# First modulation rows made in 128 copies by TensorE, K and V copied first in each tile, and the Fourier stage's modulation columns made as rows and transposed

## The chip, the cores and the metric

The kernel runs on one core of one Trainium2 chip. The metric is the device time of one execution in microseconds; a kernel's time is the median of several executions. PE is the matrix engine (TensorE), ACT is ScalarE, DVE is VectorE, POOL is GpSimd, and SP only issues DMAs here. All engines run their own instruction lists and meet at semaphores.

## The reference

A two-layer trunk for 1024 latent tokens and 256 context tokens, 1024 wide, all in float32. Layer 0 mixes tokens by windowed attention with rotary positions, layer 1 by a 2-D Fourier transform; each is followed by a mixture of 64 experts. Before each mixer the tokens are normalised and modulated by vectors that depend on the conditioning alone.

```python
def modulate(x, shift, scale):
    return (_normalize(x, MOD_EPS) * (1.0 + scale) + shift)
...
    for i in range(DEPTH):
        mod = silu_c @ w_ada[i] + b_ada[i]
        sh1, sc1, g1, sh2, sc2, g2 = [m[:, None, :] for m in jnp.split(mod, 6, axis=-1)]
        csh1, csc1, cg1, csh2, csc2, cg2 = jnp.split(silu_cc @ w_ada[i] + b_ada[i], 6, axis=-1)
        u = modulate(x, sh1, sc1)
        if kind == 0:
            uc = modulate(h, csh1, csc1)
            y, yc = attention_mixer(u, uc, attn_w_qkv[j], attn_w_o[j], attn_sinks[j], cos, sin, update_ctx)
        else:
            y = fourier_mixer(u, fnet_w[j])
        x = post_norm(x, g1 * y, ln_g[i, 0], ln_b[i, 0])
        f = moe_ffn(modulate(x, sh2, sc2), ...)
        x = post_norm(x, g2 * f, ln_g[i, 1], ln_b[i, 1])
```

So each layer needs six vectors of 1024 from a 1024 x 6144 matrix, and shift and scale are then used with all 128 tokens of a tile, which stand in the 128 partitions.

## The kernel before

The program is a chain of stages with a barrier between them: QKV (`project_qkv`, 0 to 279 us), attention, mixing and router, experts, then for layer 1 the Fourier stage (`fourier`, 1727 to 1858 us), mixing and router, experts, end. Two stages are touched.

**The QKV stage.** Tiles of 128 tokens: two of the context (CT = 2), then eight of x. First comes the modulation of layer 0 that every later step needs: shift and scale of the first norm, for the x tokens and for the context tokens. SP loads the first 2048 columns of `w_ada` in eight slices of 1 MB into the space of `w_q`, four at a time. PE multiplies each slice (L577) with the conditioning vector, so that a row of 2048 numbers lies as four pieces of 512 in partitions 0, 32, 64 and 96 of one PSUM bank (`acc[0]` for x, `acc[1]` for the context); the bias is added last by one-row products (L583). ACT copies both banks to `stage` (L533), writes the rows to memory (`mod_scratch`, `modc_scratch`, L537), and loads each back as 128 equal rows, 1 MB each, into `modc` and `mod` (L539, L540). DVE adds 1 to the scale (L450).

The tiles then run as a pipeline, step s of N + 2 = 12 steps. DVE normalises and modulates tile s into `u` (L263 to L276; POOL makes the root, L281). PE multiplies tile s - 1 with `w_kv` and, for x tiles, `w_q` (L611) into three banks `psQ`, transposes `u` of tile s (L618) into `psT`, and transposes the rotated Q and K of tile s - 2 (L629, L631) into `psqT` and `pskT`. ACT copies, in this order, `uT` of tile s (L550), V (L555), Q (L558) and K (L559) of tile s - 1, then `qT` (L566). PE's next product with `w_kv` waits for `qk_done`, the last of these copies, and for `uT_done`. DVE rotates Q and K (L466 to L477) and copies `kT` (L515). In the free time DVE also adds up the rest of the modulation: 80 slices of 512 KB (`later`, five slots: three in `ada_w`, two in `cx` once the context is used) are multiplied and accumulated at fixed places, up to ten a step (L500). SP issues their loads as slots come free. `w_q` can be loaded only when the first eight slices have been used.

**The Fourier stage.** It starts with the end of layer 0: for each of 8 tiles PE adds up the experts' outputs from memory (`total(i)`, L1977, into the one pair of banks `psY`), DVE joins them with x and normalises (L288 to L1859, POOL makes the root, L1807), ACT makes mean, square sum and the normalised `u` of the same tile (L1913 to L1924, root on POOL, L1812 and L1814), DVE folds pairs of tiles (L1843), PE transposes the folded tile (`turn`, L2005), ACT copies it (L1929), PE multiplies it with the feature table (L2016), ACT copies the features (L1934). POOL takes, for tile i, first the root of `u` of tile i - 1, then the root of the norm of tile i.

Layer 1's first shift and scale are wanted here as columns (one number per partition, `shiftL`, `scaleT`), since they act on transposed data; the other vectors as rows. The partial sums of the modulation lie in memory as 128 partitions x 2048 per third (`acc_dram`), and have to be added over the partitions. Columns: 16 pairs of one-column products, data stationary, ones moving (L1985, L1986). Rows: `rows(q)` (L1995, L1998) into a bank, in four 32-partition strips. On ACT, `columns()` copies both columns and scales the feature table by `scaleT` (L1887 to L1891, `featS`); `rows(q)` copies the row and writes it to memory, `spread(q)` loads it in 128 copies. PE's list is written out by hand:

```python
total(0); columns(); total(1); rows(1); total(2); rows(2)
for i in range(2, NT): total(i + 1); turn(i - 2); features(i - 3)
```

and ACT's is `columns()`, then per tile i: `mean(i)`, `spread`, `turned(i - 2)`, `rows(i)` for i = 1 and 2, `normal(i)`, `features(i - 3)`.

## Time and profile before

| what | us |
|---|---|
| median of 3 runs | 3095.84 (3094.52 to 3099.37) |
| the profiled execution, own time | 3098.88 |
| its span in the trace | 3096.9 |
| QKV stage | 0 to 279 |
| Fourier stage | 1727 to 1858 |
| busy in the span: PE / DVE / ACT / POOL | 92% / 52% / 21% / 16% |

The page shows a program with little slack on PE. A timeline row gives start and duration in us, the engine, the line, the operation with what it writes and reads, how many instructions were merged, and in brackets how long the engine had been idle before and what ended that. [...]

### The profile page before, as it was taken

The numbers are of one execution on the slowest core, as the hardware profiler recorded it, in microseconds if no ns is written. First come the engines' busy times: TensorE is split into PE (matmuls) and PEld (weight loads), VectorE is DVE, ScalarE is ACT, GpSimd is POOL, SyncE is SP. The second block draws the span as 40 slices with busy tenths as digits, with TensorE's granted clock in tenths as the row PEclk, the third lists the DMA queues.
The fourth block names the chain that finished last, engine by engine and source line by source line (L and its number), as shares of the span: only waits on it lengthen the run. The fifth ranks groups of instructions, "written<-read, shape, count | busy, mean of one in ns | idle before, by whom it ended". The sixth has DMA issues, their size and how long they took to land. (4 is left out here: it accounts for less than half of the span.)

```text
span 3096.9 us, 40772 instructions
## 1 busy us (share of the span) xinstructions
PE 2845.7 (92%) x15266; PEld 1384.1 (45%) x15267; DVE 1610.1 (52%) x3256; ACT 645.7 (21%) x1161; POOL 502.0 (16%) x396
## 2 busy tenths in 40 slices
PE   5998999999799999999999588997999999999983
PEld 2444666544344444444443364443434444444430
DVE  3885555466545454545453355564544545454536
ACT  0112555201111121212121240011111111111110
POOL 0000000111022222222221111101222222222211
PEclk8999999999899999999999699998999999999996
DMA  9676300201499999999997522017999999998964
GB/s 351 234 257 179 145 15 15 74 28 41 183 337 345 315 299 323 313 336 334 309 315 246 188 101 81 27 48 277 317 309 329 303 349 325 311 320 259 355 202 176
DMA packets 147387, 717.87 MB, mean 232 GB/s; under 512 B 16485, under 2 KB 21989, under 8 KB 94711
## 3 DMA queue, kind: packets, MB, share of 16 engines
q1 hardware_dynamic: 104250, 556.89, 47.1%
q0 software_dynamic: 42336, 154.16, 20.1%
q10 hardware_dynamic: 608, 4.23, 0.3%
q8 instruction: 123, 2.02, 0.3%
q14 instruction: 70, 0.57, 0.1%
HBM read 600.35 MB, written 114.86 MB: 231 GB/s over the span
## 5 line engine op out<-in xcount | busy, mean ns | idle before, releaser
L1577 PE MATMUL exG<-ring,xT 128*32 128x512 f32 (+2 forms) x4448 | 1010.6, 596 | 8.6 <-DMA ring<-in_exp_w_up_dram 6.7
L1577 PEld LDWEIGHTS exG<-ring,xT 128*32 128x32 f32 (+2 forms) x4448 | 377.5, 138 | 623.2 <-issue 618.6
L1412 DVE COPY xT<-exX 128x512 f32<-128x512 f32 x146 | 101.0, 691 | 864.9 <-PE exX L1565 864.9
L1607 PE MATMUL exD<-ring,ex_hT 128*32 128x512 f32 (+2 forms) x2224 | 520.9, 598 | 1.4 <-ACT ex_hT L1515 1.4
L1359 POOL DMA_INDIRECT y_scratch<-ex_y,idx_out x144 | 239.1, 1660 | 559.9 <-DMA y_scratch<-ex_y,idx_out 344.5
L1348 POOL DMA_INDIRECT xg<-u_scratch,idx x146 | 145.4, 996 | 849.5 <-DVEq L1407 843.1
L1607 PEld LDWEIGHTS exD<-ring,ex_hT 128*32 128x32 f32 (+2 forms) x2224 | 181.1, 137 | 224.1 <-issue 222.2
L1418 DVE RECIPROCAL ex_e<-ex_e 128x256 f32<-128x256 f32 x144 | 252.4, 1753 | 5.0
L1520 ACT ACTIVATE ex_y<-exD,w_all 128x1024 f32<-128x1024 f32 x144 | 160.4, 1114 | 432.7 <-PE exD L1607 421.4
L1515 ACT ACTIVATE ex_hT<-exH 128x256 f32<-128x256 f32 x144 | 55.2, 383 | 878.1 <-PE exH L1595 878.1
L1384 DVE TENSOR_TENSOR hot<-place,slots 128x1024 bf16<-128x1024 f32 (+3 forms) x198 | 176.5, 915 | 4.8 <-PEq L237 3.9
L1565 PE MATMUL exX<-ident,xg 128*128 128x128 f32 x1168 | 153.2, 275 | 20.5 <-DMA xg<-u_scratch,idx 20.5
L281 POOL TENSOR_TENSOR rstd<-var,halves 128x1 f32<-128x1 f32 x50 | 74.4, 1488 | 559.5 <-DVE var L267 559.5
L727 DVE TENSOR_REDUCE mx<-pair 128x2 f32<-128x1280 f32 x64 | 95.5, 1491 | 125.5 <-PE pair L839 125.5
L1565 PEld LDWEIGHTS exX<-ident,xg 128*128 128x128 f32 x1168 | 133.7, 142 | 22.8 <-DMA xg<-u_scratch,idx 20.6
L1172 PE MATMUL mixY<-w_fnet,fT 128*128 128x512 f32 x256 | 117.7, 620 | 6.0 <-PEq L237 4.6
L1172 PE MATMUL mixY<-w_o,oT 128*128 128x512 f32 x256 | 113.4, 602 | 3.1 <-PEq L237 1.7
L1505 ACT ACTIVATE xT<-exX 128x512 f32<-128x512 f32 x146 | 87.2, 597 | 126.4 <-PE exX L1565 126.4
L1193 PE MATMUL mixG<-sh_gate_up,u2T 128*128 128x512 f32 x256 | 112.6, 593 | 0.0
L611 PE MATMUL psQ<-w_q,uT 128*128 128x512 f32 x256 | 111.2, 592 | 0.0
L785 ACT ACTIVATE prob<-pair,nm 128x640 f32<-128x640 f32 x128 | 100.0, 791 | 12.9 <-DVE nm L732 12.9
L1421 DVE TENSOR_TENSOR ex_h<-ex_e,exG 128x256 f32<-128x256 f32 x144 | 89.0, 618 | 4.9
(358 smaller groups left out, 2971.0 us busy)
## 6 DMA issues: line engine op xcount, KB each, us to landing
ring<-in_exp_w_gate_dram SPq DMA_DIRECT2D x130, 1024.0 KB
ring<-in_exp_w_up_dram SPq DMA_DIRECT2D x130, 1024.0 KB
ring<-in_exp_w_down_dram SPq DMA_DIRECT2D x130, 1024.0 KB, 7.6
ada_w<-in_w_ada_dram SPq DMA_DIRECT2D x48, 512.0 KB, 5.9
cx<-in_w_ada_dram SPq DMA_DIRECT2D x32, 512.0 KB, 4.7
y_scratch<-logits SPq DMA_DIRECT2D x4, 2304.0 KB, 13.9
w_q<-in_w_ada_dram SPq DMA_DIRECT2D x8, 1024.0 KB, 8.1
u_scratch<-u SPq DMA_DIRECT2D x16, 512.0 KB, 2.6
```

What stands on the lines that cost most here:

```text
L611: last = pe.matmul(psQ[:, c], uT[:, k], cols, start=k == 0, stop=k == KT - 1)
L1172: last = pe.matmul(psY[:, c], src[:, k, t * P:(t + 1) * P], w[:, k, c * 512:(c + 1) * 512], start=k == 0, stop=k == KT - 1)
L1193: last = pe.matmul(psG[:], uT[:, t % DEEP, k], wgu[:, k], start=k == 0, stop=k == KT - 1)
L1348: pool.indirect_dma_start(out=xg[:, par], out_offset=None, in_=u_dram, in_offset=bass.IndirectOffsetOnAxis(ap=idx[:, par:par + 1], axis=0) ...
L1359: pool.indirect_dma_start(out=y_dram[layer], out_offset=bass.IndirectOffsetOnAxis(ap=idx_out[:, par:par + 1], axis=0), in_=yo[:, par], in_ ...
L1384: last = dve.tensor_tensor(hot[:, par, :, at:at + n], place[:, :, r:r + 1].to_broadcast([P, NT, n]), slots[:, start:start + n].unsqueeze(1 ...
L1412: dve.tensor_copy(xT[:, par, 0:KT // 2], psX[:, 0:KT // 2]).then_inc(xT_d, 1)
L1418: link(dve.reciprocal(e[:], e[:]))
L1520: act.activation(yo[:, par], psD[:].rearrange("p a b -> p (a b)"), ACT.Copy, scale=w_all[:, ds(b, 1)]).then_inc(y_done, 1)
L1565: last = pe.transpose(psX[:, k], xg[:, par, k * P:(k + 1) * P], ident[:])
L1577: last = pe.matmul(psG[par][p:p + m], xT[:, par, k, p:p + m], ring[:, s % RING, 0:2, k * FF:(k + 1) * FF], start=k == 0, stop=k == KT - 1)
L1607: last = pe.matmul(psD[p:p + m, c], hT[:, k * P + p:k * P + p + m], ring[:, s % RING, 2, k * D + c * 512:k * D + (c + 1) * 512], start=k = ...
```

## The change

Three edits.

1. In the QKV stage the bias products go first and the weight products end the accumulation. The row does not pass through memory any more. From `stage`, where it lies in partitions 0, 32, 64 and 96, PE multiplies each piece (one row of 512) with a row of 128 ones in the same partition, each into its own bank (`quarters`: the three of `psQ`, and `pskT`), so that all 128 partitions hold it. Context first (n = 0), then x (n = 1). ACT copies the shift half from PSUM, DVE adds 1 to the scale half while it copies it. The x rows follow after u of context tile 0.
2. In each step ACT copies V and K of the tile before first, then `uT`, then Q. `qk_done` is divided into `kv_done`, on which PE's next K/V product waits, and `qk_done`, on which only its Q product and the rotation wait.
3. In the Fourier stage all three thirds are made by `rows(q)`. The first one, shift and scale, is copied by ACT and then transposed by PE in four 128 x 128 pieces; the columns are picked out of partitions 0, 32, 64 and 96. `columns()` stands behind `total(2)` on PE and behind `mean(1)` on ACT; `rows(1)` and `rows(2)` move into steps 3 and 4, `spread` to step 6.

PE at the start of the program, before; `psqT` is where the modulation is accumulated, `t_3` holds the bias, `psT` is the transposed tile:

```order
L577 MATMUL psqT<-w_q,cond_rows 32x512 x64
L583 MATMUL psqT<-t_3,ones 32x512 x8
L618 MATMUL psT<-ident,u 128x128 x8
L611 MATMUL psQ<-w_kv,uT 128x512 x8
L618 MATMUL psT<-ident,u 128x128 x8
```

and in the changed kernel:

```order
L583 MATMUL psqT<-t_3,ones 32x512 x8
L589 MATMUL psqT<-w_q,cond_rows 32x512 x64
L598 MATMUL psQ<-qk,ones 128x512 x3
L598 MATMUL pskT<-qk,ones 128x512
L598 MATMUL psQ<-qk,ones 128x512 x3
L598 MATMUL pskT<-qk,ones 128x512
L636 MATMUL psT<-ident,u 128x128 x8
L629 MATMUL psQ<-w_kv,uT 128x512 x8
```

The bias moved in front of the weights, and eight one-row products (L598, from `stage` in `qk`) stand between them and the first transposes.

ACT in the QKV stage around one x tile in the middle, before (`uT`, V, Q, K, `qT`):

```order
L550 ACTIVATE uT<-psT 128x1024
L555 ACTIVATE v<-psQ 128x256
L558 ACTIVATE qk<-psQ 128x1024
L559 ACTIVATE qk<-psQ 128x256
L566 ACTIVATE qT<-psqT 128x1024
```

and in the changed kernel:

```order
L558 ACTIVATE v<-psQ 128x256
L560 ACTIVATE qk<-psQ 128x256
L564 ACTIVATE uT<-psT 128x1024
L566 ACTIVATE qk<-psQ 128x1024
L573 ACTIVATE qT<-psqT 128x1024
```

V and K moved in front of `uT`, Q behind it.

ACT at the head of the Fourier stage, before (the columns and the feature table, tile 0, tile 1 up to its row copy):

```order
L1887 ACTIVATE f_shift<-f_banks 128x8
L1888 ACTIVATE f_scale<-f_banks,ones 128x8
L1891 ACTIVATE feat_scaled<-feat,f_scale 128x256 x8
L1913 ACTIVATE w_fnet,u_sum<-x 128x1024
L1915 ACTIVATE u_nmean<-u_sum 128x1
L1917 ACTIVATE w_fnet,u_ss<-x,u_nmean 128x1024
L1922 ACTIVATE u_shift<-u_nmean,u_rstd 128x1
L1924 ACTIVATE w_fnet<-x,u_shift,u_rstd 128x1024
```

and in the changed kernel tile 1, behind the same five rows of tile 0:

```order
L1937 ACTIVATE w_fnet,u_sum<-x 128x1024
L1939 ACTIVATE u_nmean<-u_sum 128x1
L1941 ACTIVATE w_fnet,u_ss<-x,u_nmean 128x1024
L1908 ACTIVATE f_shift<-f_banks 128x8
L1909 ACTIVATE f_scale<-f_banks,ones 128x8
L1912 ACTIVATE feat_scaled<-feat,f_scale 128x256 x8
L1946 ACTIVATE u_shift<-u_nmean,u_rstd 128x1
L1948 ACTIVATE w_fnet<-x,u_shift,u_rstd 128x1024
```

The columns and the eight table copies moved from before tile 0 to between the square sum and the normalised `u` of tile 1.

The diff, cut to its core:

```diff
+        quarters = [psQ[:, 0], psQ[:, 1], psQ[:, 2], flat2(pskT[:])]
...
+                def scales(n, to):
+                    dve.wait_ge(spread_mm, n + 1)
+                    for j in range(2):
+                        dve.tensor_scalar(to[:, D + j * CHUNK:D + (j + 1) * CHUNK], quarters[2 + j], 1.0, None, ALU.add).then_inc(scale_done, 1)
+                    dve.wait_ge(scale_done, 2 * n + 2)
                 def vectors(s):
 
-                    if s in (0, CT):
-                        sc = modc[:, D:] if s < CT else scale1
-                        dve.wait_ge(m_in[s < CT], 16)
-                        link(dve.tensor_scalar(sc, sc, 1.0, None, ALU.add))
+                    if s == 0:
+                        scales(0, modc[:])
+                        dve.wait_ge(shift_done, 1)
+                    if s == CT:
+                        dve.wait_ge(shift_done, 2)
+                        dve.wait_ge(scale_done, 4)
...
+                    dve.wait_ge(kv_done, s + 1)
+                    dve.wait_ge(qk_done, t + 1)
...
+                    if s == 0:
+                        scales(1, mod[:, 0:2 * D])
...
-                act.wait_ge(round_done, 1)
-                for i in range(2):
+                act.wait_ge(early_mm, KT)
+                for n, i in enumerate((1, 0)):
                     act.activation(stage[:, i], acc[i], ACT.Copy).then_inc(staged, 1)
-                act.wait_ge(staged, 2)
-                kept = [mod_dram, modc_dram]
-                for i in (1, 0):
-                    act.dma_start(kept[i].rearrange("o (j c) -> (o j) c", c=CHUNK), stage[0:P:B, i]).then_inc(m_out, 16)
-                act.wait_ge(m_out, 32)
-                act.dma_start(modc[:], modc_dram.to_broadcast([P, WIDE])).then_inc(m_in[1], 16)
-                act.dma_start(mod[:, 0:WIDE], mod_dram.to_broadcast([P, WIDE])).then_inc(m_in[0], 16)
+                for n, to in enumerate((modc[:, 0:D], mod[:, 0:D])):
+                    act.wait_ge(spread_mm, n + 1)
+                    act.activation(to, flat2(psQ[:, 0:2]), ACT.Copy).then_inc(shift_done, 1)
...
-                    if s < N:
-                        act.wait_ge(uT_mm, s + 1)
-                        after(act, mm_done, s, 1)
-                        act.activation(uT[:], psT[:], ACT.Copy).then_inc(uT_done, 1)
                     if 0 <= s - 1 < N:
                         is_ctx = s - 1 < CT
                         act.wait_ge(mm_done, s)
                         slot = s - 1 + NT + 2 if is_ctx else s - 1 - CT + 1
                         act.activation(v[:, slot], psQ[:, 2, KVW:], ACT.Copy)
                         after(act, rope_done, s - 1, 1)
-                        if not is_ctx:
-                            act.activation(qk[:, 0:QW], psQ[:, 0:2].rearrange("p a b -> p (a b)"), ACT.Copy)
-                        act.activation(qk[:, QW:], psQ[:, 2, 0:KVW], ACT.Copy).then_inc(qk_done, 1)
+                        act.activation(qk[:, QW:], psQ[:, 2, 0:KVW], ACT.Copy).then_inc(kv_done, 1)
+                    if s < N:
+                        act.wait_ge(uT_mm, s + 1)
+                        after(act, mm_done, s, 1)
+                        act.activation(uT[:], psT[:], ACT.Copy).then_inc(uT_done, 1)
+                    if CT <= s - 1 < N:
+                        act.activation(qk[:, 0:QW], psQ[:, 0:2].rearrange("p a b -> p (a b)"), ACT.Copy).then_inc(qk_done, 1)
...
+                pe.wait_ge(b_in, 16)
+                for i in (1, 0):
+                    for j in range(QUAD):
+                        pe.matmul(acc[i][j * B:(j + 1) * B], ones[0:1, 0:B], bias[0:1, j * CHUNK:(j + 1) * CHUNK],
+                                  start=True, stop=False)
                 for k in range(KT):
                     pe.wait_ge(early_in[k % len(early)], 16 * (k // len(early) + 1))
                     for i in (1, 0):
                         for j in range(QUAD):
                             last = pe.matmul(acc[i][j * B:(j + 1) * B], rows[:, i, k, :],
-                                             early[k % len(early)][:, j * CHUNK:(j + 1) * CHUNK], start=k == 0, stop=False)
+                                             early[k % len(early)][:, j * CHUNK:(j + 1) * CHUNK], start=False, stop=k == KT - 1)
                     last.then_inc(early_mm, 1)
-                pe.wait_ge(b_in, 16)
-                for i in (1, 0):
+                for n, i in enumerate((1, 0)):
+                    pe.wait_ge(staged, n + 1)
+                    if n:
+                        pe.wait_ge(shift_done, 1)
+                        pe.wait_ge(scale_done, 2)
                     for j in range(QUAD):
-                        last = pe.matmul(acc[i][j * B:(j + 1) * B], ones[0:1, 0:B], bias[0:1, j * CHUNK:(j + 1) * CHUNK],
-                                         start=False, stop=True)
-                last.then_inc(round_done, 1)
+                        last = pe.matmul(quarters[j], ones[j * B:j * B + 1, :], stage[j * B:j * B + 1, i], start=True, stop=True)
+                    last.then_inc(spread_mm, 1)
...
+                            pe.wait_ge(shift_done, 2)
+                            pe.wait_ge(scale_done, 4)
...
-                        after(pe, qk_done, s - 1, 1)
+                        after(pe, kv_done, s - 1, 1)
                         for c in (2,) if is_ctx else (2, 0, 1):
+                            if c == 0 and s - 1 > CT:
+                                pe.wait_ge(qk_done, s - 1 - CT)
...
+        psC = banks[:, 4].rearrange("p (c q) -> p c q", q=P)
         psT = banks[:, 2:4].rearrange("p a (k c) -> p (a k) c", c=P)
-        rowacc = [banks[:, 7], banks[:, 6]]
+        rowacc = [banks[:, 6], banks[:, 7], banks[:, 6]]
...
-                    act.activation(shiftL[:], psM[:, 0:KT], ACT.Copy, scale=float(SEQ))
-                    act.activation(scaleT[:], psM[:, KT:], ACT.Identity, bias=ones[:, 0:1]).then_inc(col_done, 1)
+                    at = psC[:, :, 0:P:B].rearrange("p c j -> p j c")
+                    act.activation(shiftL[:].rearrange("p (j c) -> p j c", j=2), at[:, 0:2], ACT.Copy, scale=float(SEQ))
+                    act.activation(scaleT[:].rearrange("p (j c) -> p j c", j=2), at[:, 2:4], ACT.Identity, bias=ones[:, 0:1]).then_inc(col_done, 1)
...
+                    if q == 0:
+                        act.activation(first, rowacc[0], ACT.Copy).then_inc(staged, 1)
+                        return
...
-                columns()
+                rows(0)
                 for i in range(NT):
                     if i < NT - 1:
                         mean(i)
-                    if i == 2:
+                    if i == 1:
+                        columns()
+                    if i == 6:
                         spread(1)
-                    if i == 3:
                         spread(2)
                     if i >= 2:
                         turned(i - 2)
-                    if i in (1, 2):
-                        rows(i)
                     if i < NT - 1:
                         normal(i)
                     if i >= 3:
                         features(i - 3)
+                    if i in (3, 4):
+                        rows(i - 2)
...
-                    pe.wait_ge(acc_in[0], 16)
-                    pe.wait_ge(b_in, 16)
-                    for b in range(2 * KT):
-                        pe.matmul(psM[:, b:b + 1], mod[:, b * P:(b + 1) * P], ones[:, 0:1], start=True, stop=False)
-                        last = pe.matmul(psM[:, b:b + 1], bias[0:1, b * P:(b + 1) * P], ones[0:1, 0:1], start=False, stop=True)
+                    pe.wait_ge(staged, 1)
+                    for c in range(QUAD):
+                        last = pe.transpose(psC[:, c], first[:, c * P:(c + 1) * P], ident[:])
...
+                total(1)
+                rows(0)
+                total(2)
                 columns()
-                total(1)
-                rows(1)
-                total(2)
-                rows(2)
                 for i in range(2, NT):
                     if i + 1 < NT:
                         total(i + 1)
                     turn(i - 2)
+                    if i in (3, 4):
+                        rows(i - 2)
```

## Rows read from the trace of the kernel before

**Rows 1.** The page, busy us (share of the span) xinstructions

```profile
PE 2845.7 (92%) x15266; PEld 1384.1 (45%) x15267; DVE 1610.1 (52%) x3256; ACT 645.7 (21%) x1161; POOL 502.0 (16%) x396
```

**Rows 2.** Timeline of the start: start us, us, engine, line, operation, idle before and releaser

```profile
25.73 1.92 PE L577 MATMUL psqT<-w_q,cond_rows 128*32 128x512 f32 x16 [2.05 <-DMA w_q<-in_w_ada_dram]
...
29.57 1.09 ACT L533 ACTIVATE qk<-psqT 128x512 f32<-128x512 f32 x2 [26.18 <-PE psqT L583]
...
30.11 0.15 DVE L267 TENSOR_SCALAR var<-mean_var 128x1 f32<-128x1 f32 x1
...
44.63 0.69 DVE L450 TENSOR_SCALAR modc<-modc 128x1024 f32<-128x1024 f32 x1 [14.37 <-DMA modc<-modc_scratch]
...
48.12 1.94 PE L618 MATMUL psT<-ident,u 128*128 128x128 f32 x8 [18.62 <-DVE u L276]
...
51.17 9.19 PE L611 MATMUL psQ<-w_kv,uT 128*128 128x512 f32 x16 [1.11 <-ACT uT L550]
```

**Rows 3.** Timeline of the QKV stage: what stands around the gap before K/V

```profile
62.99 7.10 PE L611 MATMUL psQ<-w_kv,uT 128*128 128x512 f32 x16 [1.76 <-ACT qk L559]
...
97.11 7.10 PE L611 MATMUL psQ<-w_kv,uT 128*128 128x512 f32 x16 [2.24 <-ACT qk L559]
...
143.24 1.02 ACT L550 ACTIVATE uT<-psT 128x1024 f32<-128x1024 f32 x1 [20.98 <-PE psT L618]
...
144.55 0.69 DVE L515 COPY kT<-pskT 128x512 f32<-128x512 f32 x1 [1.52 <-PE pskT L631]
...
145.77 1.49 DVE L466 TENSOR_TENSOR t<-qk,rope 128x1280 f32<-128x1280 f32 x1 [0.52 <-ACT qk L559]
...
145.88 7.10 PE L611 MATMUL psQ<-w_kv,uT 128*128 128x512 f32 x16 [1.36 <-ACT qk L559]
...
168.94 0.69 DVE L515 COPY kT<-pskT 128x512 f32<-128x512 f32 x1 [1.52 <-PE pskT L631]
```

**Rows 4.** Timeline of the Fourier stage's head

```profile
1740.70 0.58 PE L1985 MATMUL f_banks<-ones,mod 128*128 128x1 f32 x2 [4.79 <-DMA mod<-acc_scratch]
...
1756.66 0.58 PE L1986 MATMUL f_banks<-ones,f_feat 1*128 1x1 f32 x2
...
1762.36 1.06 PE L1998 MATMUL f_banks<-f_feat,ones 1*32 1x512 f32 x8
...
1757.71 3.30 ACT L1891 ACTIVATE feat_scaled<-feat,f_scale 128x256 f32<-128x256 f32 x8
...
1760.97 1.22 DVE L288 TENSOR_TENSOR fT<-f_banks,fT 128x1024 f32<-128x1024 f32 x1 [17.67 <-PE f_banks L1977]
...
1768.24 1.22 DVE L288 TENSOR_TENSOR fT<-f_banks,fT 128x1024 f32<-128x1024 f32 x1
...
1774.17 1.23 DVE L1843 TENSOR_TENSOR w_fnet<-w_fnet 128x1024 f32<-128x1024 f32 x1 [0.51 <-ACT w_fnet L1924]
...
1792.81 1.22 DVE L288 TENSOR_TENSOR fT<-f_banks,fT 128x1024 f32<-128x1024 f32 x1 [0.37 <-PE f_banks L1977]
```

**Rows 5.** Timeline, attention: the scores of one pair of heads

```profile
294.13 0.92 PE L834 MATMUL pair<-kT,qT_in 64*128 64x384 f32 x4
```

**Rows 6.** Stretches: us, busy us of PE, PEld, DVE, ACT, POOL, granted clock, DMA share, GB/s

```profile
31.00:32.00 1.00, 0.00 (x0) 0.00 (x0) 0.00 (x0) 0.00 (x0) 0.00 (x0) 0.72 1.07 397
```

**Rows 7.** DMA issues, us to landing; last line: the first twelve slices in ada_w

```profile
w_kv<-in_attn_w_qkv_dram SPq DMA_DIRECT2D x1, 2048.0 KB, 16.3
w_q<-in_attn_w_qkv_dram SPq DMA_DIRECT2D x1, 2048.0 KB, 24.2
DMA to landing us min/median/max: 3.6/6.0/13.6
```

**Rows 8.** Timeline, u of x tile 1: DVE makes it, PE takes it

```profile
82.94 1.28 DVE L276 SCALAR_TENSOR_TENSOR u<-u,rstd,mod 128x1024 f32<-128x1024 f32 x1 [0.52 <-POOL rstd L281]
...
93.40 1.04 PE L618 MATMUL psT<-ident,u 128*128 128x128 f32 x8
```

**Rows 9.** DMA issue of y tile 1

```profile
fT<-y_scratch SPq DMA_DIRECT2D x1, 1024.0 KB, 9.1
```

32 lines of the change are left out of this document (16 added, 16 removed).

## The prediction, made before the changed kernel was run

> **What bounds the kernel now.** The page's busy shares come first: PE is busy in 92% of the span [rows 1]. A cut therefore pays only where PE waits, or where work stands in front of PE. The change touches two such stretches, the QKV stage (0 to 279 us) and the head of the Fourier stage (1727 to 1822 us), so I read the timeline of each, engine by engine.
>
> In the first stretch the chain is visible row by row [rows 2]. The last of 64 modulation matmuls ends at 27.65 (25.73 + 1.92). The bias matmuls follow, ACT copies at 29.57, and the rows go out to memory and come back as 128 copies. DVE gets the first at 44.63, PE transposes at 48.12 and multiplies at 51.17. PE is empty for 18.6 us of this. From then on PE is the pace: one x tile each 24.38 us, with one gap per tile, between pskT (ends 144.5) and the next K/V matmul (145.88, 1.36 idle), while ACT works off uT, V, Q and K in that order [rows 3].
>
> In the Fourier stage DVE is the pace later (about 8 us a tile: 24.6 for three, 1768.24 to 1792.81), but its second tile starts at 1760.97, since PE spends 1740.70 to 1757.2 on 64 records for one-column products and only then adds up tile 1 [rows 4]. [...]
>
> **Part 1, the start.** Times are those of the profile of before.
> - The bias matmuls move ahead of the first weights. They run while PE would wait for w_ada. The first 16 records after an idle start run at half rate, so they end near 8.3 instead of the first slice's 6.9, but the later slices are paced by their transfers, and the last one is again done at 27.65. ACT copies from 27.7 instead of 29.57: 1.9 us. If this cover failed, 1.4 us would come back.
> - One copy takes 0.55 (1.09 for two), so the context row is staged at 28.3.
> - The spread is four products of one row by 512 columns, 128 output rows wide, each from another 32-row strip and into another bank. No such row exists in before. Lower bound: one product's time, 0.89 (7.10 for eight [rows 3]). Upper bound: four in series, 3.5. The nearest row is the pair of heads in the attention stage, which lie in different 64-row halves: four records of 384 columns take 0.92, where two such products in series would take 1.3 (0.89 x 384/512 each) [rows 5]. So strips overlap, and I take 1.0: done at 29.4.
> - [...] No row of before shows four strips, so the rival below keeps its chance.
> - DVE is not ready before 30.26 in any case, when the statistics of the context tile end [rows 2]. It then adds 1 to the scale out of PSUM, two pieces of 128x512. A PSUM copy of that size takes 0.69 [rows 3], with overlap 1.3 for both, against 0.69 for the whole in SBUF [rows 2]: plus 0.6. Done at 31.6. ACT moves the shift beside it (1.0).
> - From the end of the scale (45.32) to the transposes (48.12) before took 2.8: transposes now at 34.4, K/V at 37.5 instead of 51.17. **Gain 13.7.** [...]
> - PE's clock: it had fallen to half by 32 [rows 6], 2 us after PE stopped, and I leave it as slow as before in the first K/V product.
> - What is late next: w_kv landed at 33.9 (issued 17.61, 16.3 to land), early enough [rows 7]. The second half of w_q is needed at 57.7 and landed by 56.4 at the latest (issue over at 32.2, 24.2 to land); 2 MB of broadcast are gone before it, some 5 us at the 400 GB/s of that stretch [rows 6]. The slices for DVE are late: they are issued from 50.6 on and the slowest took 13.6 [rows 7], so about 64, or 59 without those 2 MB, and DVE now wants the first at 53. DVE stalls 6 us. Its u for x tile 1 was done at 84.2, 9 us before PE took it at 93.40 [rows 8], and is then still 3 us ahead. So this costs nothing, but it takes most of the cover.
>
> **Part 2, K and V first.** V, then K are copied as soon as the matmuls end (before uT can start, 0.7 after 142.3), then uT, then Q under PE's next K/V product. PE then waits for uT (ends 144.26) or for its own pskT (144.4, since successive records overlap by 0.15). Start 144.4 for 145.88: 1.5 on six tiles, 9.0. On the two tiles behind context tiles uT is the limit: 62.35 for 62.99, 0.64 twice. On the first x tile 95.55 for 97.11: 1.56. **Gain 11.8** [rows 3]. The new wait before the Q product (qk_done) is met 6 us early. DVE's rotation gets Q at 145.2 instead of 145.77, so its own 0.52 wait goes as well: its cycle without waits is 24.39 - 1.52 - 0.5 = 22.35, PE's new cycle 22.9. DVE has 0.5 us left per tile; that is the thinnest cover of the forecast.
>
> **Part 3, Fourier.** Tile 1 of y landed at 1737.5 (issued 1728.41, 9.1 to land [rows 9]). PE sums it at once: 3.7 at half clock, to 1741.2. [...] DVE starts tile 1 when tile 0 is out, 1743.3 (1760.97 less the 17.67 idle), instead of 1760.97: 17.6. What comes back:
> - [...] POOL takes u's root before tile 1's own, so tile 1 ends 0.35 late; DVE starts tile 2 at 1751.0 instead of 1768.24.
> - The feature scaling, 3.7 (3.30 and two small ones), now stands between mean and normal of tile 1 on ACT, where a row copy and a DMA issue of 1.6 stood. The fold on DVE, 5.93 after the start of tile 2 before, comes at 8.0: 2.1.
> - rows(1) and rows(2) move into PE's loop, once 3.4 at half clock and once 2.1. After them stand the feature products and the sum for DVE's next tile, which was already 0.37 late at 1792.81. [...] Bounds: 0 and 5.5.
> The 16 column products become four transposes of 1.1 in all under DVE. **Gain 17.6 - 0.35 - 2.1 - 2.3 = 12.9.**
>
> **Sum.** 13.7 + 11.8 + 12.9 = 38.4. The profiled run took 3098.88 (span 3096.9, 2.0 around it), 3.0 above the median, so I subtract from the median: 3095.84 - 38.4 = 3057.4. Everything between and after the two stretches is only moved.
>
> **Rivals.**
> - Four strips in series. For it: no row shows four. Against: the heads. The spread ends at 31.9, the second occupies PE from 33.2 to 36.7 (40.2 at half clock), in front of the transposes: 2.3 to 5.8 lost, 3059.7 to 3063.2. Chance 0.12.
> - DVE sets the pace of the QKV stage. For it: 0.5 us of margin, late first slices. 0.5 to 1 us on 7 tiles: 3061 to 3064.5. Chance 0.12.
> - The rows in the Fourier loop cost their full time, twice over what I book: 3060.5 to 3064. Chance 0.12.
> - [...] Chance 0.07.
> - Slower than before: the weight slices cannot follow. 80 slices pass a ring of five. Needed is one per 2.29 us; one slot turns in landing time plus 1.28. The ring sets the pace from a landing of 10.2 us; the median is 6.0 and the longest of the first twelve 13.6. At 13.6 for all, 238 us instead of 176: 3119. It makes the kernel slower than before from 12.1 us on. Chance 0.02.
> - The change does not shorten the gap (PE finds the next wait where the old one was): 3066 to 3069, that is without the 9 to 11.8. Chance 0.02.
>
> **How the numbers follow.** The forecast itself, 3054 to 3061, has 0.55. The range 3052 to 3065 takes in the first four rivals and leaves out the last two and a little of each tail. 0.2% is 6.2 us, about what a measurement can tell. Every case but one is faster by more: faster 0.97, same 0.01, slower 0.02.
>
> **What would show it.** Transposes of tile 0 near 34.4 and K/V near 37.5; four spread records overlapping; K/V starts 22.9 apart; DVE still waiting for pskT, and not PE for u; DVE's second Fourier tile at 17.6 less than before relative to the first; a fold wait of about 2.6 in tile 2. Wrong would be: PE waits for u or kr on x tiles, spread records in series, or a Fourier loop longer than 8 us per tile.

## The result, and the profile after

| | kernel before | changed kernel |
|---|---|---|
| median, us | 3095.68 (3094.52 to 3099.37, 4 runs) | 3061.81 (3057.43 to 3063.01, 4 runs) |
| profiled execution, own time | 3098.88 | 3061.07 |
| its span in the trace | 3096.9 | 3059.2 |

The ratio of the two is 0.9886, 95% interval 0.9869 to 0.9903: the changed kernel is faster by 33.9 us of the medians. Two later measurements on other chips gave 0.9882 (0.9866 to 0.9898) and 0.9890 (0.9871 to 0.9909), that is 37.2 and 36.3 us. The forecast was 38.4 us and 3057.4.

The spans differ by 37.7 us. I cut both at the same events: the first attention product ends the QKV stage, the first DMA issue for y begins the Fourier stage, the eighth join of a tile on DVE ends its paced part, and the first product of the next mixing stage follows.

| stretch | before | after | gained |
|---|---|---|---|
| start to the second tile's transposes | 60.20 | 48.51 | 11.7 |
| from there to the first attention product | 224.82 | 213.02 | 11.8 |
| to the first DMA issue of the Fourier stage (untouched) | 1441.98 | 1444.23 | -2.25 |
| to the eighth join | 81.64 | 65.20 | 16.4 |
| to the mixing stage | 64.14 | 64.15 | 0.0 |
| to the end (untouched) | 1224.12 | 1224.09 | 0.0 |

So the two stages gave 39.9 us, and 2.25 of that are hidden by a stretch that the change does not touch (in other traces of this study it took 1441.2 to 1446.6, whatever the kernel). One trace is one execution: two later ones of the same changed kernel, set against the same trace of before, gave 25.2 + 16.4 = 41.6 and 25.2 + 11.3 = 36.5 us in the two stages. The sections on the clock say where they differ.

The page of the changed kernel, busy time by engine. Beside [rows 1], PE lost 10 us of work and has 93% for 92%. PEld counts LDWEIGHTS records, 15239 beside the 15238 MATMUL records of PE:

```profile
PE 2835.9 (93%) x15238; PEld 1368.2 (45%) x15239; DVE 1611.6 (53%) x3258; ACT 649.9 (21%) x1164; POOL 502.5 (16%) x396
```

**The start.** Timeline of the changed kernel, PE, then DVE and ACT (start us, us, engine, line, operation, idle before and releaser):

```profile
4.66 3.63 PE L583 MATMUL psqT<-t,ones 1*32 1x512 f32 x16 [4.66 <-DVE cond_rows L438]
...
27.07 1.92 PE L589 MATMUL psqT<-w_q,cond_rows 128*32 128x512 f32 x16 [0.97 <-DMA w_q<-in_w_ada_dram]
29.71 0.71 PE L598 MATMUL psQ<-qk,ones 1*128 1x512 f32 x3 [0.72 <-ACT qk L544]
29.73 0.69 PE L598 MATMUL pskT<-qk,ones 1*128 1x512 f32 x1
30.25 0.60 PE L598 MATMUL psQ<-qk,ones 1*128 1x512 f32 x3
30.27 0.59 PE L598 MATMUL pskT<-qk,ones 1*128 1x512 f32 x1
...
35.56 1.94 PE L636 MATMUL psT<-ident,u 128*128 128x128 f32 x8 [1.50 <-DVE u L274]
38.61 10.06 PE L629 MATMUL psQ<-w_kv,uT 128*128 128x512 f32 x16 [1.11 <-ACT uT L564]
48.51 1.04 PE L636 MATMUL psT<-ident,u 128*128 128x128 f32 x8
```

```profile
29.74 0.69 DVE L261 BATCH_NORM_STATS2 bn<-cx 128x6 f32<-128x512 f32 x1 [19.24 <-DMA cx<-in_ctx_dram]
...
31.49 0.68 DVE L448 TENSOR_SCALAR modc<-psQ 128x512 f32<-128x512 f32 x1
```

These answer to [rows 2]. The weights end at 28.99 (27.65 before). Each of the four spread products is two records, as the eight K/V products are x16; a transpose is one (eight are x8). The first ones of all four (three into `psQ`, one into `pskT`) run from 29.71 on, the second ones from 30.25, and all are done at 30.87: 1.16 us, beside one another. DVE begins with the context tile at 29.74 (28.43 before), scales right behind its statistics at 31.49, for 44.63, and the wait of PE for `u` is 1.50 for 18.62. Transposes at 35.56, K/V at 38.61: both 12.56 earlier. The first K/V product then takes 10.06 where it took 9.19, so that 11.7 are left at the second tile. The granted clock was 0.50 at the first transposes (35.50 to 37.50, 1.94 for eight) and 1.00 at the second ones (48.51 to 49.55, 1.04 for eight); "half clock" below is a granted 0.50.

**K and V first.** Timeline around a K/V product in the middle of the stage, by engine; it answers to [rows 3]:

```profile
126.39 0.39 ACT L558 ACTIVATE v<-psQ 128x256 f32<-128x256 f32 x1 [19.12 <-PE psQ L629]
126.68 0.38 ACT L560 ACTIVATE qk<-psQ 128x256 f32<-128x256 f32 x1
127.27 1.03 ACT L564 ACTIVATE uT<-psT 128x1024 f32<-128x1024 f32 x1 [0.21 <-PE psT L636]
128.19 1.02 ACT L566 ACTIVATE qk<-psQ 128x1024 f32<-128x1024 f32 x1
```

```profile
127.94 0.60 PE L649 MATMUL pskT<-ident,kr 128*128 128x128 f32 x4
128.38 4.10 PE L629 MATMUL psQ<-w_kv,uT 128*128 128x512 f32 x9
```

The K/V product starts at 128.38 without a bracket, so PE did not wait (the row is cut where the window ends; the whole product takes 7.11). The releasers of PE's waits (all of the QKV stage: waited for, us in total, times, longest) no longer name the copy of Q and K:

```profile
PE psQ L629 <- ACT uT L564: 3.6, 4, 1.1
```

In the kernel before, the same view has this row:

```profile
PE psQ L611 <- ACT qk L559: 13.5, 9, 2.2
```

**Fourier.** Timeline of the head, PE, ACT and DVE; it answers to [rows 4]:

```profile
1719.47 1.54 PE L2021 MATMUL f_banks<-mod,ones 128*32 128x512 f32 x8
...
1746.82 1.07 PE L2021 MATMUL f_banks<-mod,ones 128*32 128x512 f32 x8
```

```profile
1731.73 3.30 ACT L1912 ACTIVATE feat_scaled<-feat,f_scale 128x256 f32<-128x256 f32 x8
```

```profile
1714.26 1.23 DVE L286 TENSOR_TENSOR fT<-f_banks,fT 128x1024 f32<-128x1024 f32 x1 [7.61 <-PE f_banks L2002]
1721.56 1.22 DVE L286 TENSOR_TENSOR fT<-f_banks,fT 128x1024 f32<-128x1024 f32 x1
...
1736.59 1.23 DVE L1863 TENSOR_TENSOR w_fnet<-w_fnet 128x1024 f32<-128x1024 f32 x1 [2.35 <-ACT w_fnet L1948]
...
1763.04 1.23 DVE L286 TENSOR_TENSOR fT<-f_banks,fT 128x1024 f32<-128x1024 f32 x1 [0.27 <-PE f_banks L2002]
```

DVE's second tile comes 7.30 after its first, with no wait; the 17.67 us of [rows 4] are gone. The first fold waits 2.35 for `u` of tile 1, which stands behind the feature table on ACT. The first eight records of `rows(1)` (1746.82) take 1.07 at a granted clock of 1.00, and DVE waits only 0.27 for PE afterwards.

### The profile page after: what moved, and what is told of

It reads as the page before. It is cut to its first block and busy times, and to the rows that moved or that the text cites. A ratio compares the mean times of both kernels' runs of the same rounds, so it can differ in the third digit from the quotient of the medians.

```text
span 3059.2 us, 40722 instructions
## 1 busy us (share of the span) xinstructions
PE 2835.9 (93%) x15238; PEld 1368.2 (45%) x15239; DVE 1611.6 (53%) x3258; ACT 649.9 (21%) x1164; POOL 502.5 (16%) x396
```

## The experiments

### Each part alone

**Theory.** The three parts act in places that do not touch, and their gains add. **Rival.** A later wait swallows part of what an earlier edit frees, so that the parts alone give more than together.

`start_only`: the start as changed, the old order of ACT's copies, the old Fourier stage. The edit that differs from the changed kernel:

```diff
+                    if s < N:
+                        act.activation(uT[:], psT[:], ACT.Copy).then_inc(uT_done, 1)
...
+                        if not is_ctx:
+                            act.activation(qk[:, 0:QW], psQ[:, 0:2].rearrange("p a b -> p (a b)"), ACT.Copy)
                         act.activation(qk[:, QW:], psQ[:, 2, 0:KVW], ACT.Copy).then_inc(kv_done, 1)
-                    if s < N:
-                        act.activation(uT[:], psT[:], ACT.Copy).then_inc(uT_done, 1)
-                    if CT <= s - 1 < N:
-                        act.activation(qk[:, 0:QW], psQ[:, 0:2].rearrange("p a b -> p (a b)"), ACT.Copy).then_inc(qk_done, 1)
```

> The kernel before with the first part alone: bias first, rows spread by PE, no way through memory. ACT's order and the Fourier stage are those of before. Theory A (each part moves only what follows it, and the parts add up): K/V of context tile 0 starts at 38.6 instead of 51.2, the second transposes 11.7 us earlier than before, and the whole program 11.7 us shorter, 3084. Rival B (the stages that follow, above all the experts, give back 4 to 5 us of any shift): the same landmarks, but the program only 7 to 8 us shorter.

`kv_only`: the kernel before, with the new order of copies and the two semaphores. On ACT:

```diff
-                    if s < N:
-                        act.activation(uT[:], psT[:], ACT.Copy).then_inc(uT_done, 1)
...
-                        if not is_ctx:
-                            act.activation(qk[:, 0:QW], psQ[:, 0:2].rearrange("p a b -> p (a b)"), ACT.Copy)
-                        act.activation(qk[:, QW:], psQ[:, 2, 0:KVW], ACT.Copy).then_inc(qk_done, 1)
+                        act.activation(qk[:, QW:], psQ[:, 2, 0:KVW], ACT.Copy).then_inc(kv_done, 1)
+                    if s < N:
+                        act.activation(uT[:], psT[:], ACT.Copy).then_inc(uT_done, 1)
+                    if CT <= s - 1 < N:
+                        act.activation(qk[:, 0:QW], psQ[:, 0:2].rearrange("p a b -> p (a b)"), ACT.Copy).then_inc(qk_done, 1)
```

> The kernel before with the second part alone: V and K copied before uT, Q after it, with the divided semaphore. Theory A: the gaps before K/V shrink by 0.64 twice, 1.56 once and 1.5 six times, 11.8 us, so 3084; x tiles 22.86 apart instead of 24.38. Rival B: 7 to 8 us in the program. Rival C (DVE had slack here only because the start was slow or quick): the tiles are more than 23 us apart.

`fourier_only`: the kernel before, with the whole new function `fourier`. On PE:

```diff
-                columns()
                 total(1)
-                rows(1)
+                rows(0)
                 total(2)
-                rows(2)
+                columns()
                 for i in range(2, NT):
                     if i + 1 < NT:
                         total(i + 1)
                     turn(i - 2)
+                    if i in (3, 4):
+                        rows(i - 2)
```

> The kernel before with the third part alone. Theory A: DVE's last tile of the stage starts 16.4 us earlier, counted from the stage's first load, and the program is 16.4 us shorter, 3079. My forecast of 12.9 for this part would give 3083. Rival B: 4 us less than the landmark says.

`after_again`: the changed kernel, on the same chip.

> The changed kernel once more, to see its time with more executions than the four there are. The landmarks of its trace say 11.7 + 11.9 + 16.4 = 40 us, the median of four said 33.9. Theory A: the true difference is 36 to 40 and the rest is the spread of single executions, 3056 to 3060. Rival B: 34 again, 3062, and the three parts alone add up to the same 34.

The kernel before had a median of 3096.94 there (10 runs).

| kernel | median, us | ratio (95%) | gain of medians | gain in the trace |
|---|---|---|---|---|
| start_only | 3084.10 | 0.9957 (0.9943 to 0.9971) | 12.8 | 11.7 at the second tile, 9.9 at the first attention product |
| kv_only | 3086.05 | 0.9962 (0.9949 to 0.9975) | 10.9 | 12.0 at the first attention product |
| fourier_only | 3084.64 | 0.9962 (0.9949 to 0.9976) | 12.3 | 16.2 at the eighth join |
| after_again | 3059.74 | 0.9882 (0.9866 to 0.9898) | 37.2 | 25.2 and 16.4 |

The parts sum to 36.0, together they give 37.2: within the intervals, which are some 4 us to either side for each part, they add, and the rival finds no support. Behind the Fourier stage nothing was given back either (the last two rows of the table of stretches). The combined kernel and `start_only` came in where theory A had them (3056 to 3060, and 3084), `kv_only` 2 us above its 3084.

`fourier_only` missed theory A: 3079 expected, 3084.64 measured. Its median gain, 12.3, is 3.9 below the 16.2 of its own trace, which is rival B by the number, and near the 12.9 of the prediction. The profiled execution, 3081.42, was the fastest of its five. What the other four did differently has no trace; a fall of PE's clock in the loop, shown below in other executions at 3.3 to 4.5 us, would cost about as much, but here it stays open.

Another number asks for a reading: `start_only` loses 1.8 between the second tile and the end of its stage. Its product with `w_kv` for the second x tile, behind a gap of 2.24 that the old order of copies leaves, takes 8.80 for 7.10, because the granted clock fell (timeline of PE; then stretches: us, busy us of PE, PEld, DVE, ACT, POOL, granted clock, DMA share, GB/s):

```profile
85.38 8.80 PE L626 MATMUL psQ<-w_kv,uT 128*128 128x512 f32 x16 [2.24 <-ACT qk L565]
```

```profile
86.00:88.00 2.00, 2.00 (x4) 0.69 (x3) 2.00 (x5) 0.00 (x0) 0.00 (x0) 0.50 0.32 131
```

So a gap of 2.24 us cost 3.9 in this execution. The kernel before has the same gap at the same product ([rows 3], 97.11: idle 2.24, then 7.10) and kept its clock (granted 1.00 from 97 to 104).

### Where the bias belongs

The prediction booked 1.9 us for the bias in front. **Theory A:** the bias products, at half rate from 4.66 to 8.3, free the first slice late, and every later transfer into that space is late with it. **Theory B:** the late end of the weights has another cause.

`bias_gap` puts the bias just before the last slice:

```diff
-                pe.wait_ge(b_in, 16)
-                for i in (1, 0):
-                    for j in range(QUAD):
-                        pe.matmul(acc[i][j * B:(j + 1) * B], ones[0:1, 0:B], bias[0:1, j * CHUNK:(j + 1) * CHUNK],
-                                  start=True, stop=False)
                 for k in range(KT):
+                    if k == 7:
+                        pe.wait_ge(b_in, 16)
+                        for i in (1, 0):
+                            for j in range(QUAD):
+                                pe.matmul(acc[i][j * B:(j + 1) * B], ones[0:1, 0:B], bias[0:1, j * CHUNK:(j + 1) * CHUNK],
+                                          start=False, stop=False)
```

> The changed kernel, with the eight bias products issued right before the last weight slice's products (k == 7) instead of before the first one's; nothing else moves. In the changed kernel the last weight product ended at 28.99, in the kernel before at 27.65. Theory A (the bias products in front run at half rate from 4.66 to 8.3, so the first slice is freed late and every later transfer into its slot is late as well): without them the last weight product ends near 27.7; DVE then becomes the limit with its statistics at 30.3, transposes of context tile 0 start at 34.4 instead of 35.56, and everything after is 1.1 to 1.2 us earlier (first attention matmul near 260.4, if the clock does not differ). Theory B (the late end has another cause, such as the transfer of the bias or of conditioning rows sharing the queues): the last weight product stays at 29.0 plus up to 1.1 for the bias products in the way, and the transposes at 35.5 or later.

`bias_last` puts it behind all weights, and ACT waits for it:

```diff
-                act.wait_ge(early_mm, KT)
+                act.wait_ge(bias_mm, 1)
...
-                        pe.matmul(acc[i][j * B:(j + 1) * B], ones[0:1, 0:B], bias[0:1, j * CHUNK:(j + 1) * CHUNK],
-                                  start=True, stop=False)
                 for k in range(KT):
...
+                        last = pe.matmul(acc[i][j * B:(j + 1) * B], ones[0:1, 0:B], bias[0:1, j * CHUNK:(j + 1) * CHUNK],
+                                  start=False, stop=True)
+                last.then_inc(bias_mm, 1)
```

> The changed kernel, with the eight bias products behind all weight products as in the kernel before, and ACT's copy waiting for them; the rest of the start as changed. Theory A: the last weight product ends at 27.65 again, the bias ends and ACT copies at 29.57 (it was 29.06 with the bias first, 29.57 before), the spread ends near 31.4, the transposes of context tile 0 start near 36.0 (35.56 with the bias first), so moving the bias first was worth only 0.5 us, not the 1.9 that the prediction booked. Theory B (the bias products in front are not what delays the slices): the last weight product ends at 29.0 and ACT copies at 30.9, transposes at 37.4.

SP's issues of the eight slices, first of the kernel before, then of the changed one. The last four wait for a slot that PE has freed, so the row's length shows when that was:

```profile
2.00 14.58 SPq L374 DMA_DIRECT2D w_q<-in_w_ada_dram  x8
```

```profile
2.00 16.45 SPq L373 DMA_DIRECT2D w_q<-in_w_ada_dram  x8
```

PE in `bias_gap`, then DVE:

```profile
23.75 1.92 PE L585 MATMUL psqT<-t,ones 1*32 1x512 f32 x16
...
34.05 1.94 PE L637 MATMUL psT<-ident,u 128*128 128x128 f32 x8 [0.55 <-DVE u L274]
```

```profile
28.24 0.69 DVE L261 BATCH_NORM_STATS2 bn<-cx 128x6 f32<-128x512 f32 x1 [17.81 <-DMA cx<-in_ctx_dram]
```

PE in `bias_last`, then DVE:

```profile
27.47 1.92 PE L590 MATMUL psqT<-t,ones 1*32 1x512 f32 x16
...
35.77 1.94 PE L637 MATMUL psT<-ident,u 128*128 128x128 f32 x8 [0.56 <-DVE u L274]
```

```profile
31.69 0.69 DVE L448 TENSOR_SCALAR modc<-psQ 128x512 f32<-128x512 f32 x1 [1.52 <-PE pskT L599]
```

Theory A holds. The first 16 records of the program, whatever they were, took longer than the same ones later: the bias 3.63 in front (1.05 each) and 1.92 in `bias_gap` (0.59 each), the first weights of the kernel before 1.06 each, where they took 0.59 later. The fifth slice, the first that needs a freed slot, was issued at 11.92 in the changed kernel and at 10.60 in `bias_gap`; over all traces at 11.5 to 12.2 with the bias in front (eight) and at 10.4 to 10.6 without it there (six). In `bias_gap` the bias runs where PE would wait for the last slice, the weights end at 27.57, and the transposes start at 34.05 for 35.56: 1.5 us. In `bias_last` the weights end at 27.5 too, the bias costs its 1.9 behind them, DVE waits 1.52 for the spread, and the transposes start at 35.77: the bias in front is worth 0.2 us, not 1.9. Each of the two is a single execution; the transposes of the changed kernel's own start lie between 35.24 and 36.45 in five traces, so the gain of `bias_gap` (1.2 to 2.4) is clear of that, and the 0.2 can't be told from nothing. The traces also show which engine the late transfers hit: in the changed kernel the context tile lands late as well (SP issues it behind the slices; DVE begins with it at 29.74, in `bias_gap` at 28.24), and DVE's statistics, not PE's spread, then end last. In `after_again` and `after_third` the two end within 0.2 of each other, with the spread last. Over all traces of the study the weights ended at 28.7 to 29.9 with the bias in front (eight) and at 27.3 to 28.3 without it there (six, the kernel before among them).

### Do four strips overlap?

`series` prices the rival: all four products of a spread read the piece in partition 0. The second to fourth quarters of the rows are replaced by the first, so its later stages compute with other numbers (its span is 3299.9), and only its start is read.

```diff
-                        last = pe.matmul(quarters[j], ones[j * B:j * B + 1, :], stage[j * B:j * B + 1, i], start=True, stop=True)
+                        last = pe.matmul(quarters[j], ones[0:1, :], stage[0:1, i], start=True, stop=True)
```

> The changed kernel, but all four products of a spread read the row piece in partition 0 instead of those in partitions 0, 32, 64 and 96; so the second to fourth quarter of shift and scale hold the first quarter's values (part of the computation is replaced), with the same number, size and order of operations. It prices the rival of the prediction in which the four strips do not overlap. Theory A (products in distinct 32-row strips run side by side, 1.16 us for four in the changed kernel; in the same strip they run one after another): the first spread takes 3.5 us (4 x 0.89) instead of 1.16, and the second spread 3.5 to 7, in front of the transposes of tile 0. The transposes start 2.3 us later for the first spread (37.9), and up to 3.5 more if the second one still runs then. Theory B (the 1.16 us come from something else, such as the single row that is contracted): the spread takes 1.16 here too and nothing moves.

PE in `series`:

```profile
29.82 2.84 PE L598 MATMUL psQ<-qk,ones 1*128 1x512 f32 x6 [0.72 <-ACT qk L544]
32.50 1.02 PE L598 MATMUL pskT<-qk,ones 1*128 1x512 f32 x2
34.99 5.45 PE L598 MATMUL psQ<-qk,ones 1*128 1x512 f32 x6 [1.47 <-DVE modc L448]
40.24 1.91 PE L598 MATMUL pskT<-qk,ones 1*128 1x512 f32 x2
42.08 1.97 PE L636 MATMUL psT<-ident,u 128*128 128x128 f32 x8
```

The first spread takes 3.70 (29.82 to 33.52) for 1.16, both at a granted clock of 1.00, the second 7.16 at half clock (0.50 from 35.00 to 42.10), and the transposes start at 42.08, 6.5 later. So it is the four strips that make 1.16 us, 3.2 times faster than in series.

### The clock in the start

`warm` adds products of ones with ones into the bank that the transposes overwrite, behind each spread:

```diff
                     last.then_inc(spread_mm, 1)
+                    for k in range(8 if n == 0 else 6):
+                        pe.matmul(psT[:, k], ones[:], ones[:], start=True, stop=True)
```

> The changed kernel, plus eight products of ones with ones (128x128 each) into the bank psT behind the first spread and six behind the second; they are overwritten by the transposes and not read. [...] Theory A (the idle stretch sets the clock): the granted clock stays at 1.00 from 31 to 48, the eight transposes of tile 0 take 1.04 instead of 1.94, the first K/V product 7.1 instead of 10.06, and the second tile's transposes (48.5 in the changed kernel) start 3 to 4 us earlier, less 0 to 1 for the added products in front of the first transposes. Theory B (the fall was decided by the idle time before, during the transfers of the slices): the clock falls at about the same time in spite of them, the first K/V product takes 9 to 10, and all is equal or up to 1 us later.

The stretch from 34 to 35, first of the changed kernel, then of `warm` (columns as above):

```profile
34.00:35.00 1.00, 0.06 (x4) 0.00 (x0) 0.96 (x2) 0.89 (x1) 0.00 (x0) 0.65 1.01 403
```

```profile
34.00:35.00 1.00, 1.00 (x11) 1.00 (x11) 1.00 (x1) 0.91 (x1) 0.00 (x0) 1.00 1.03 410
```

PE in `warm`:

```profile
35.33 1.07 PE L638 MATMUL psT<-ident,u 128*128 128x128 f32 x8
37.50 7.13 PE L631 MATMUL psQ<-w_kv,uT 128*128 128x512 f32 x16 [1.11 <-ACT uT L564]
44.48 1.04 PE L638 MATMUL psT<-ident,u 128*128 128x128 f32 x8
```

The 0.65 of the changed kernel is the mean of a stretch between 1.00 (33 to 34) and 0.50 (35.50 to 37.50). Theory A: the clock stays at 1.00, the transposes take 1.07 for 1.94 and the product 7.13 for 10.06; the second tile comes at 44.48 for 48.51, and the first attention product at 257.54 for 261.53. All 4.0 us last to the end of the stage. But the trace that this is set against has the slowest first K/V product of the five with the same start. The traces, in us:

| trace | weights end | transposes, tile 0 | first K/V takes | second tile | first attention product |
|---|---|---|---|---|---|
| changed kernel, first | 28.99 | 35.56 | 10.06 | 48.51 | 261.53 |
| `after_again` | 29.38 | 35.38 | 8.53 | 46.80 | 259.80 |
| `after_third` | 29.24 | 35.24 | 8.79 | 46.91 | 259.82 |
| `cols_later` | 28.90 | 35.50 | 9.56 | 47.96 | 261.02 |
| `rows_head` | 29.85 | 36.45 | 9.36 | 48.70 | 261.61 |
| `bias_gap` | 27.57 | 34.05 | 9.12 | 46.06 | 258.99 |
| `warm` | 28.71 | 35.33 | 7.13 | 44.48 | 257.54 |
| `all_four` (below) | 28.33 | 34.62 | 7.13 | 43.74 | 256.71 |

The first five rows have the same code in this stage. Against them `warm` is worth 2.3 to 4.1 us at its end. The two kernels with the added products are the only ones of the study whose first K/V product took 7.13. The time of the one execution of `warm` was 3059.62, only 1.5 below the profiled run of the changed kernel. The trace says where the rest went: 3.8 were lost in the Fourier stage and 2.4 in the stretch before it, and 3.7 came back behind it, all in places that the edit does not touch.

### The clock in the Fourier stage

`warm` and `bias_last` show what the changed kernel's first trace does not. Their Fourier stages took 69.0 and 68.9 to the eighth join, for 65.2. Timeline of `bias_last`, PE and DVE, and a stretch of it:

```profile
1747.22 1.60 PE L2022 MATMUL f_banks<-mod,ones 128*32 128x512 f32 x8
1748.75 1.93 PE L2025 MATMUL f_banks<-f_feat,ones 1*32 1x512 f32 x8
1750.61 5.60 PE L2043 MATMUL f_banks<-feat_scaled,w_fnet 128*128 128x256 f32 x16
```

```profile
1758.20 1.23 DVE L286 TENSOR_TENSOR fT<-f_banks,fT 128x1024 f32<-128x1024 f32 x1 [2.94 <-PE f_banks L2003]
```

```profile
1749.72:1751.72 2.00, 2.00 (x11) 0.93 (x4) 1.90 (x6) 1.93 (x5) 0.78 (x3) 0.50 0.00 0
```

The granted clock was 0.63 in the first eight records of `rows(1)` and 0.50 in the others and in the first features (1748 to 1754), where the changed kernel's first trace has 1.00 (1745 to 1765). The sum for DVE's next tile stands behind them, and DVE waits 2.94. Nothing in the two kernels differs from the changed one there. It is a matter of the execution: in front of this point PE stands idle again and again (4.01 and 1.69 in the changed kernel's first trace, 4.09 and 1.77 in `bias_last`), and the level falls there in some executions and not in others. Two edits test what would cure it.

`cols_later` moves ACT's table behind `u` of tile 1, so that the fold comes early:

```diff
-                    if i == 1:
-                        columns()
                     if i == 6:
                         spread(1)
...
                         normal(i)
+                    if i == 1:
+                        columns()
```

> The changed kernel, with ACT's columns() (the two column copies and the eight copies of the feature table, 3.7 us) behind normal(1) instead of between the square sum and the normalised u of tile 1. Theory A (the fold of tiles 0 and 1 on DVE waits for u of tile 1, which stands behind the 3.7 us; the wait before the first fold, 2.35 in the changed kernel, delays every later DVE step): the wait falls to about 0.5, the fold comes 1.8 us earlier and so does everything that DVE starts after it; about 1.8 us less in the Fourier stage, if the features of tile pair 0 still find their table in time (they start 15 us after the first fold). Theory B (the wait is given back at the next stop, where DVE waits for PE's sum or for landings of y): the fold is earlier, the fourth tile's start is not, and the time is the same within 0.5.

`rows_head` moves `rows(1)` and `rows(2)` on PE to the head, where PE idles:

```diff
                 columns()
+                rows(1)
+                rows(2)
                 for i in range(2, NT):
...
-                    if i in (3, 4):
-                        rows(i - 2)
```

> The changed kernel, with PE's rows(1) and rows(2) (16 products each) moved from behind turn(1) and turn(2) in the loop to the head, right behind columns(). [...] Theory A (at the head they fill PE's idle stretch, and in the loop PE has less to do in front of the sum that DVE waits for): no wait of DVE for PE over 0.5 in the loop in any case, the time is 0 to 3 us better than the changed kernel's, by how often the lower clock hits there. [...]

The kernel before: 3095.51. `cols_later`: 3058.91, ratio 0.9880 (0.9864 to 0.9897). `rows_head`: 3059.42, 0.9882 (0.9866 to 0.9899). By time neither can be told from the changed kernel; the traces tell more. In `cols_later` the first fold does not wait and DVE's fourth tile starts 2.2 earlier (31.09 after the stage's begin for 33.29). Then the clock falls (granted 0.50 from 1744 to 1750), and DVE waits here:

```profile
1754.29 1.22 DVE L286 TENSOR_TENSOR fT<-f_banks,fT 128x1024 f32<-128x1024 f32 x1 [2.89 <-PE f_banks L2002]
```

So in this trace it is theory B by its number, but not by its mechanism: the fold's gain was not taken back by the next stop as such, but by a fall of the clock that the changed kernel has too, in other executions. In `rows_head`, DVE's tiles 4 to 8 are 7.92 apart with no wait for PE (the changed kernel: 0.27 once, at best), and the fold wait is still there, 2.34; theory A, with a gain of 0.3 against the undisturbed traces. Its `rows(1)` and `rows(2)` took 1.26 for the first eight records, at a granted 0.81, and 1.06 for each later eight, at 1.00, and PE stood idle for 5.00 us behind them. That PE's sum is early enough even at half clock is seen in the last experiment.

### Four edits together

`all_four` is `bias_gap`, `warm`, `cols_later` and `rows_head` in one kernel. `after_third` is the changed kernel beside it on the same chip.

> The changed kernel with four edits together: the bias products right before the last weight slice, the eight and six added products behind the spreads, ACT's columns() behind normal(1), and PE's rows(1) and rows(2) at the head of the Fourier stage. Theory A (each edit removes its own loss: 1.5 us at the first transposes by the bias, 4.0 at the second ones by the clock, of which about 1 us may already be in the first; 2.2 by the earlier fold; 0.3 and no half-clock stretch by the rows at the head): the second transposes start near 43.2 (48.51 in the changed kernel), DVE's eighth join of the Fourier stage 62.7 after its begin (65.2 there), and the time is 6 to 9 us below the changed kernel's, 3051 to 3054 where that has 3060. Theory B (the gain in the Fourier stage is given back to PE's clock, as in the run with only columns() moved, where the fold came 2.2 us earlier and DVE then waited 2.89 for PE): the join at 65 to 66, the time 4 to 6 us below.

> The changed kernel as it is, beside the one with four edits on the same chip. Theory A: 36 to 38 us below the kernel before, as in the two earlier measurements (ratio 0.9886 and 0.9882). Theory B: none. Its trace shows once more whether the granted clock falls to 0.50 in the loop of the Fourier stage, which happened in three of six executions that have the rows there.

| kernel | median, us | runs | ratio (95%) |
|---|---|---|---|
| before | 3096.10 | 3091.34 to 3100.64 | |
| after_third | 3059.85 | 3057.84 to 3064.26 | 0.9890 (0.9871 to 0.9909) |
| all_four | 3048.80 | 3044.45 to 3053.98 | 0.9853 (0.9831 to 0.9875) |

The combined kernel beats both, by 11.0 us of the medians; no run of the one reaches the other. The profiled executions differ by 11.6: 3.1 in the QKV stage, 7.1 to the eighth join, and a net 1.3 in stretches that no edit touches (-2.3 and +3.6). Of the 7.1, some 4.5 are a fall of the clock that `after_third` had and `all_four` covered. Against the changed kernel's first trace, without that fall, the edits give 4.8 in the QKV stage (256.71 for 261.53 at the first attention product; against the five traces of the table above 3.1 to 4.9) and 2.6 from the first join to the eighth (54.15 for 56.70), 5.7 to 7.5 in all. That is about the 6 to 9 expected. The median's 11.0 is above it. Falls of 3 to 4.5 us in four of nine executions add some 1.7 on average, which leaves 2 to 4 without a cause; the four executions of `all_four` themselves spread over 9.5 us.

PE in `all_four`, the start and then the loop:

```profile
43.74 1.04 PE L639 MATMUL psT<-ident,u 128*128 128x128 f32 x8
...
1739.13 1.97 PE L2034 MATMUL f_banks<-ident,w_fnet 128*128 128x128 f32 x8 [1.59 <-DVE w_fnet L1866]
1740.90 4.61 PE L2045 MATMUL f_banks<-feat_scaled,w_fnet 128*128 128x256 f32 x16
1745.43 1.94 PE L2005 MATMUL f_banks<-fT,pairs 128*64 128x512 f32 x8
```

```profile
1748.23 1.22 DVE L286 TENSOR_TENSOR fT<-f_banks,fT 128x1024 f32<-128x1024 f32 x1
```

The second tile's transposes start at 43.74 (43.2 expected), the eighth join comes 63.26 after the stage's begin (62.7 expected). In the loop PE is again at half clock for a while (1.97, granted 0.50, and 4.61, granted 0.78, for what takes 1.09 and 3.62 at 1.00), but without the rows its sum ends at 1747.37, 0.86 before DVE asks for it. The half clock is still there; in this execution it is covered.

DVE in `after_third`, at the same place:

```profile
1755.51 1.23 DVE L286 TENSOR_TENSOR fT<-f_banks,fT 128x1024 f32<-128x1024 f32 x1 [4.12 <-PE f_banks L2002]
```

Here the changed kernel itself loses 4.12 at the spot, and its stage took 70.3 to the eighth join. The expectation counted three of six executions with this fall. Over all traces of the study it is nine executions with the rows in the loop: in four (`bias_last`, `warm`, `cols_later`, `after_third`) DVE waited 2.9 to 4.1 us, in one (`series`) 1.2, in four (the changed kernel's first trace, `after_again`, `bias_gap`, `fourier_only`) 0.27. With the rows at the head there are two executions, and neither waited.

## Why the prediction was right, point by point

**The bound.** Right. What was cut was PE's idle time and one block of PE's work in front of DVE, and it came back almost in full: 39.9 us in the two stages for 38.4 foreseen. That the sum is this near owes something to luck, since the start gave 2.0 less than forecast and the Fourier stage 3.5 more, and the later traces of the same kernel gave 41.6 and 36.5.

**The start, 13.7 forecast, 11.7 measured.** One step failed, and costs 1.2 of the 2.0; the rest is the spread of single executions.
- "They run while PE would wait for w_ada ... and the last one is again done at 27.65." It was done at 28.99. The products were costed at their own time, and covered by a wait of PE; but the wait was for a ring of transfers that PE's own progress feeds, and a delay of 1.3 at the first slice (8.22 for the 6.91 of `bias_gap`) came out as 1.34 at the last. The prediction had named this very price ("If this cover failed, 1.4 us would come back") and left it at nothing. Nor was DVE ready at 30.26 "in any case": the context tile is issued behind the slices (18.49 for 16.62), so its statistics ended at 31.57, and here they, not the spread, set the transposes at 35.56. `bias_gap` shows the gain when the cover is real: transposes at 34.05, where the forecast had 34.4.
- The first K/V product was left "as slow as before". It took 10.06 for 9.19 in these two traces. Over all, it took 8.8 to 9.3 with the old start (three traces) and 8.5 to 10.1 with the new one (six), so the step held, and the second tile was reached 11.7, 13.4 and 13.3 us sooner in the three traces of the changed kernel. The rival at 0.07 had PE's clock kept through the start, worth 3.0 (9.19 less 7.10 and 1.94 less 1.04). This kernel does not keep it by itself (0.50 at its first transposes); with the added products of `warm` it stayed at 1.00, worth 2.3 to 4.1.
- The spread, taken as 1.0, took 1.16. The rival's price, 2.3 to 5.8, was 6.5 in `series`; the rival itself is out.
- The rest held: 2.8 from scale to transposes (2.79), the second spread (32.91 to 34.06) and DVE's two pieces for it (35.33 to 36.61) beside other work. DVE's stall for the slices was 4.8, not 6, and `u` of x tile 1 was ready at 75.45, 5.0 ahead of PE (80.49), not 3.

**K and V first, 11.8 forecast, 11.8 measured.** K/V products start 22.86 apart (22.9). What stays are waits for `uT`, as said: 1.11 on the second context tile, 0.68 on each of the first two x tiles. (The gap of 2.24 at 97.11, which the prediction puts on the first x tile, is the second's.) DVE still waits for `pskT` (0.48 on the tile shown, 0.17 to 1.44 on four others, nothing on one, at 151.44), so that the thin cover held, and the DVE rival is out. `kv_only` gives the same 12.0 alone.

**Fourier, 12.9 forecast, 16.4 measured in the profiled execution.** 17.6 for the second tile: measured 17.62. The fold wait: 2.35 for a forecast of 2.6, net 1.84 for 2.1. Two terms were mis-sized:
- POOL's order, 0.35: nothing. The third tile's join came 7.26 after the second's, for 7.27 before. (And the first join was itself 0.55 earlier after the stage's begin, which is not the change's: it comes after 8.54 to 9.05 with the old stage and after 8.41 to 9.16 with the new one.)
- `rows(1)` and `rows(2)`, 2.3: nothing here, 3.3 to 4.5 where the clock falls (the stage from its first join to its eighth took 56.70 here, 59.97 in `bias_last`, 61.15 in `after_third`). The booked half of the price was, by luck, near the mean of two cases, but as a description of any execution it was wrong. No run shows the 2.3 of the sum: it was my estimate, 1.7 as half of the first 3.4, for a clock that rises earlier with more work in front, and 0.6 of the second 2.1, for PE's slack. What the runs showed in its place is a granted clock of 1.00 at the first eight records of `rows(1)` in the first trace (1.07), 0.63 in `bias_last` (1.60) and 0.50 in `after_third` (1.94). The rival "cost their full time" had 0.12, and four to five of nine executions show it.

**The sum against the median.** 38.4 was taken from the median, though the profiled execution of before lay 3.0 above it. Between the two profiled executions the change gave 37.8; between medians 33.9, 37.2 and 36.3. Part of this may be the term above: an execution without the fall gains 3 to 4.5 us over one with it, and a median stands between. It is not the main part of the spread, though: the profiled execution of `after_third` had the largest fall and was still the fastest of its four. One untouched stretch varies by up to 5.4 us between traces, so what is left can't be assigned.

**The rivals.** Ring of slices: landing stayed at a median of 5.8 for the slices in `ada_w` (4.5 in `cx`), far from the 12.1 that would turn the sign. (80 slices at the 2.29 us that the prediction asks for are 183 us, not its 176, so the sign would turn at 12.6; nothing hangs on it.) Gap not shortened: out. Both had 0.02.

## What to carry to other kernels

A product placed "into a wait for a DMA" was not free where the wait was for a ring that this engine's own progress refills (the weights ended at 28.99 with the bias in front, at 27.57 in `bias_gap`); it was free in the last such wait, behind which no slice had to be issued. When an engine paces another with little slack, count its work at the half clock, not at the mean of both levels (behind the same `rows(1)` DVE waited 0.27 in one trace and 4.12 in another): work that is not urgent belongs to the idle stretch in front of the loop. In both executions that had it there its groups of eight records took 1.06 to 1.26, at a granted 0.81 to 1.00, and DVE did not wait; by the 5.00 us that PE then stood idle in `rows_head`, it would be covered at half clock too (an estimate: the 4.4 us of the four groups of eight would become some 7.5). Broadcasting a row over the partitions through PE, from four strips at once, took 1.16 us where the way through memory took 14 (ACT's copies done at 30.66, DVE's row there at 44.63); DVE then takes 1.28 for its scale from PSUM, where it took 0.69 from SBUF.

## What the hardware showed that I had not expected

- Four one-row products of 512 columns from four 32-partition strips: 1.16 us together; from one strip 3.70. At half clock the four took 2.1 (32.60 to 34.69 in `after_third`, granted 0.50).
- Fourteen small products of no use, 3.6 us of PE time, made the stage 2.3 to 4.1 us shorter than in five traces without them, with the granted clock at 1.00 from 31 to 48.
- The granted clock fell in some executions of one and the same program and not in others, at the same place: the first eight records of `rows(1)` took 1.07 (granted 1.00) behind idle stretches of 4.01 and 1.69, and 1.94 (0.50) behind 5.03 and 2.90 in `after_third`, the same program; in `bias_last` they took 1.60 (0.63) behind 4.09 and 1.77. A single trace is not enough to say what such a place costs.
- A delay of 1.3 us in the first of eight slices was not absorbed: the fifth to seventh were used 1.6 to 2.3 later than in `bias_gap`, the last ended 1.4 later, 20 us after the delay, and the transfer of the context tile to another engine was 1.5 late.
